# Row sums, row statistics, tap diagonals and tile turns put elsewhere in a two-layer decoder trunk

## What was changed

The diagonal of a tap step is built two steps after its own instead of in it, and is numbered by step. In both mixers the turn of the last tile but one stands behind the last tile's four blocks and no longer ahead of its fourth. In the query stage VectorE sums tile i + 2 while tile i is multiplied (before: tile i + 1), the passes of the norm of tile i + 1 move one block earlier, and so does the narrowing. In the last stage the second sum also yields the row's total (`accum_out`), ScalarE makes from it the negative mean and then the sum of squares about it (`Square` with a bias, `accum_out`, the squares themselves into PSUM), and the root; `bn_stats` and `bn_aggr` go. There the sum of tile i + 1 stands ahead of the norm's passes of tile i, and the rows have four buffers for three.

```diff
--- before.py
+++ after.py
@@ -175,7 +175,7 @@
     d_hr, d_hw = ring("d_hr", 3), ring("d_hw", 2)
     d_w, d_wc, d_xg, d_y = ring("d_w", NSLOT), ring("d_wc", NSLOT), ring("d_xg", NXG), ring("d_y", NY)
     d_wkv, d_wq, d_ch, d_ya, d_yb = count("d_wkv"), ring("d_wq", 4), ring("d_ch", 2), count("d_ya"), count("d_yb")
-    d_fh, d_fy, d_fo = ring("d_fh", 3), ring("d_fy", 3), ring("d_fo", 3)
+    d_fh, d_fy, d_fo = ring("d_fh", 4), ring("d_fy", 3), ring("d_fo", 4)
 
     PSA = nc.alloc_psum_tensor("ps", [128, 4096], F32)
     PS = [PSA[:, 512 * i:512 * (i + 1)] for i in range(8)]
@@ -353,7 +353,7 @@
 
         g = 4 * j + fq
         pe.wait_ge(v_cv.h, v_cv.at('y', j))
-        pe.wait_ge(v_cv.h, v_cv.at('diag', j, fq))
+        pe.wait_ge(v_cv.h, v_cv.at('diag', g))
         if g >= 2:
             pe.wait_ge(a_cv.h, a_cv.at('z', g - 2))
         PC = PS[4 + g % 2]
@@ -432,6 +432,15 @@
             act_z(NJ - 1, fq)
         act_square(NJ - 1)
 
+    def dve_diag(g):
+
+        if g == 0:
+            dve.wait_ge(d_tap.h, 16)
+        if g >= NPH:
+            dve.wait_ge(p_cv.h, p_cv.at('taps', g - NPH))
+        dve.tensor_tensor(out=diag[g % NPH][:].rearrange("p s a b -> p (s a) b"), in0=cbv('eye').unsqueeze(1).broadcast_to([128, NSH * NPH, 32]),
+                          in1=wtap[:, g, :].unsqueeze(2).broadcast_to([128, NSH * NPH, 32]), op=ALU.mult).then_inc(v_cv.h, v_cv.up('diag', g))
+
     def dve_conv():
         for i in range(2):
             dve.memset(yb[i][:, :, 0:8], 0.0).then_inc(v_cv.h, v_cv.up('pad', i))
@@ -451,13 +460,10 @@
             if ph == NPH - 1:
                 dve.wait_ge(v_cv.h, v_cv.n)
                 dve.tensor_tensor(out=y[:, :, 12:52], in0=y[:, :, 12:52], in1=cbv('padmask').unsqueeze(1).broadcast_to([128, NPH, 40]), op=ALU.mult).then_inc(v_cv.h, v_cv.up('y', j))
-
-            if q == 0:
-                dve.wait_ge(d_tap.h, 16)
-            if j > 0:
-                dve.wait_ge(p_cv.h, p_cv.at('taps', 4 * (j - 1) + ph))
-            dve.tensor_tensor(out=diag[ph][:].rearrange("p s a b -> p (s a) b"), in0=cbv('eye').unsqueeze(1).broadcast_to([128, NSH * NPH, 32]),
-                              in1=wtap[:, 4 * j + ph, :].unsqueeze(2).broadcast_to([128, NSH * NPH, 32]), op=ALU.mult).then_inc(v_cv.h, v_cv.up('diag', j, ph))
+            if q >= 2:
+                dve_diag(q - 2)
+        dve_diag(len(STEPS) - 2)
+        dve_diag(len(STEPS) - 1)
 
     def pool_conv():
         for j in range(1, NJ):
@@ -629,7 +635,7 @@
                         logits_rows(i - 2)
                     if l == 0:
                         pe_spread(i + 2)
-                if q == 3 and i > 0:
+                if q == 3 and 0 < i < last:
                     turn(i - 1)
                 if i > 0:
                     pe.wait_ge(v_mx.h, v_mx.at('sum', l, i - 1, q))
@@ -638,6 +644,8 @@
                 for kc in range(NJ):
                     m = pe.matmul(P[0:n, :], lhsT=lhs(kc, i, c0, n), rhs=w[:, kc, q * 512:(q + 1) * 512], start=False, stop=(kc == NJ - 1))
                 m.then_inc(p_mx.h, p_mx.up('block', l, i, q))
+            if i == last:
+                turn(i - 1)
             if i > 0:
                 logits(i - 1)
         logits_rows(last - 1)
@@ -1512,8 +1520,9 @@
                     if i + 1 < NQ:
                         if b == 1:
                             root(i + 1)
+                        if b == 2:
+                            narrow(i + 1)
                         if b == 3:
-                            narrow(i + 1)
                             turned(i + 1)
         out(NQ - 1)
 
@@ -1593,35 +1602,42 @@
             v.tensor_tensor(out=qrow[:, 0:nh, 0:8], in0=rc[:, 0:nh, 0, :], in1=rsn[:, 0:nh, 1, :], op=ALU.subtract).then_inc(s.h, s.up())
             v.tensor_tensor(out=qrow[:, 0:nh, 8:16], in0=rc[:, 0:nh, 1, :], in1=rsn[:, 0:nh, 0, :], op=ALU.add).then_inc(s.h, s.up('rope', i))
 
-        sum_a(0)
-        sum_b(0)
+        def total(i):
+            if i < NQ:
+                sum_a(i)
+                sum_b(i)
+
+        total(0)
         stats(0)
         centre(0)
         scale(0)
         zero(0)
+        total(1)
         for i in range(NQ):
             nx = i + 1 < NQ
-            if nx:
-                sum_a(i + 1)
-                sum_b(i + 1)
             take(i, 0)
             if NBLK[i] == 1:
+                stats(i + 1)
+                centre(i + 1)
+                scale(i + 1)
+                zero(i + 1)
+                rope(i, 4)
+                total(i + 2)
+            else:
                 if nx:
                     stats(i + 1)
                     centre(i + 1)
+                take(i, 1)
+                if nx:
                     scale(i + 1)
-                    zero(i + 1)
-            else:
-                for b in range(1, 5):
-                    if nx:
-                        if b == 1:
-                            stats(i + 1)
-                        if b == 2:
-                            centre(i + 1)
-                        if b == 3:
-                            scale(i + 1)
-                    take(i, b)
-            rope(i, 4 if NBLK[i] == 1 else 36)
+                take(i, 2)
+                if i + 2 < NQ:
+                    sum_a(i + 2)
+                take(i, 3)
+                if i + 2 < NQ:
+                    sum_b(i + 2)
+                take(i, 4)
+                rope(i, 36)
 
     def sp_query():
         ys_done(sp, 0)
@@ -1862,7 +1878,7 @@
 
     gf = sb("gam_ffn1", [128, D], P0 + SLOTB)
     bf = sb("bet_ffn1", [128, D], P0 + SLOTB + 8192)
-    fh = [sb(f"fh{k}", [128, D], P0 + 2 * SLOTB + k * 8192) for k in range(3)]
+    fh = [sb(f"fh{k}", [128, D], P0 + (2 * SLOTB + k * 8192 if k < 3 else 16384)) for k in range(4)]
     fy = [[sb(f"fy{'ab'[k]}{i}", [128, D], (P0, P0 + 3 * SLOTB, XS)[i] + 8192 * k) for k in range(2)] for i in range(3)]
     NF = len(TILES1)
 
@@ -1871,9 +1887,9 @@
             if i == 0:
                 for k in range(3):
                     sp.wait_ge(d_hr[k].h, d_hr[k].n)
-            if i >= 3:
-                sp.wait_ge(d_fo[i % 3].h, d_fo[i % 3].at('o', i - 3))
-            sp.dma_start(out=fh[i % 3][:, :], in_=hres[2][i * 128:(i + 1) * 128, :]).then_inc(d_fh[i % 3].h, d_fh[i % 3].up('h', i, by=16))
+            if i >= 4:
+                sp.wait_ge(d_fo[i % 4].h, d_fo[i % 4].at('o', i - 4))
+            sp.dma_start(out=fh[i % 4][:, :], in_=hres[2][i * 128:(i + 1) * 128, :]).then_inc(d_fh[i % 4].h, d_fh[i % 4].up('h', i, by=16))
 
     def sp_final():
         def load_y(i):
@@ -1890,30 +1906,48 @@
             sp_load_h(i + 2)
             load_y(i + 2)
             sp.wait_ge(v_fn.h, v_fn.at('ln', i))
-            sp.dma_start(out=out_d[i * 128:(i + 1) * 128, :], in_=fh[i % 3][:, :]).then_inc(d_fo[i % 3].h, d_fo[i % 3].up('o', i, by=16))
-        for k in range(3):
+            sp.dma_start(out=out_d[i * 128:(i + 1) * 128, :], in_=fh[i % 4][:, :]).then_inc(d_fo[i % 4].h, d_fo[i % 4].up('o', i, by=16))
+        for k in range(4):
             sp.wait_ge(d_fo[k].h, d_fo[k].n)
 
     def dve_final():
         v, s = dve, v_fn
         v.wait_ge(v_ex.h, v_ex.n)
+
+        def total(i):
+            if i < NF:
+                r = fh[i % 4]
+                st, mv, sd, rs = lnw[i % 3]
+                v.wait_ge(d_fh[i % 4].h, d_fh[i % 4].at('h', i))
+                v.wait_ge(d_fy[i % 3].h, d_fy[i % 3].at('y', i))
+                v.scalar_tensor_tensor(out=r[:, :], in0=r[:, :], scalar=ALPHA, in1=fy[i % 3][0][:, :], op0=ALU.mult, op1=ALU.add).then_inc(s.h, s.up())
+                v.wait_ge(s.h, s.n)
+                v.scalar_tensor_tensor(out=r[:, :], in0=r[:, :], scalar=1.0, in1=fy[i % 3][1][:, :], op0=ALU.mult, op1=ALU.add, accum_out=mv[:, 0:1]).then_inc(s.h, s.up('sum', i))
+
+        total(0)
         for i in range(NF):
-            r = fh[i % 3]
-            v.wait_ge(d_fh[i % 3].h, d_fh[i % 3].at('h', i))
-            v.wait_ge(d_fy[i % 3].h, d_fy[i % 3].at('y', i))
-            v.scalar_tensor_tensor(out=r[:, :], in0=r[:, :], scalar=ALPHA, in1=fy[i % 3][0][:, :], op0=ALU.mult, op1=ALU.add).then_inc(s.h, s.up())
-            v.wait_ge(s.h, s.n)
-            v.tensor_tensor(out=r[:, :], in0=r[:, :], in1=fy[i % 3][1][:, :], op=ALU.add).then_inc(s.h, s.up('sum', i))
+            r = fh[i % 4]
+            st, mv, sd, rs = lnw[i % 3]
+            total(i + 1)
+            v.wait_ge(a_fn.h, a_fn.at('sd', i))
+            v.reciprocal(out=rs[:, :], in_=sd[:, :]).then_inc(s.h, s.up())
             if i == 0:
                 v.wait_ge(d_gam.h, d_gam.at('ffn1'))
                 v.wait_ge(d_bet.h, d_bet.at('ffn1'))
-            dve_norm_rows(v, s, r, 128, i, gf, bf, a_fn, a_fn.at('sd', i), (i,))
+            v.scalar_tensor_tensor(out=r[:, :], in0=r[:, :], scalar=st[:, 0, 0:1], in1=gf[:, :], op0=ALU.add, op1=ALU.mult).then_inc(s.h, s.up())
+            v.wait_ge(s.h, s.n)
```

(10 more changed lines are left out.)

## The program it belongs to

```python
def layer_norm(x, g, b):
    mu = jnp.mean(x, axis=-1, keepdims=True)
    var = jnp.mean(jnp.square(x - mu), axis=-1, keepdims=True)
    return (x - mu) * lax.rsqrt(var + LN_EPS) * g + b

def conformer_conv(h, w_in, b_in, w_dw, b_dw, ln_g, ln_b, w_out, b_out):
    u = h @ w_in + b_in                                   # (L, 2D), D = 2048
    y = u[..., :d] * jax.nn.sigmoid(u[..., d:])           # GLU
    y = causal depthwise convolution of y, 31 taps, + b_dw
    y = jax.nn.silu(layer_norm(y, ln_g, ln_b))
    return y @ w_out + b_out

# layer 0: mix = conformer_conv(h); layer 1: mix = attention (window 128, sinks, 32 heads, 4 kv heads)
for layer in range(2):
    if layer == 1:
        q = rope_partial((h @ w_q + b_q).reshape(B, L, 32, 64), pos)
        mix = swa_with_sinks(q, k_sh, v_sh, sinks) .reshape(B, L, D) @ w_o + b_o
    h = layer_norm(ALPHA * h + mix, ln_mix_g[layer], ln_mix_b[layer])
    ffn = hier_moe(h, ...)                 # top-1 of 4 groups, top-2 of its 8 experts, FF = 256
    h = layer_norm(ALPHA * h + ffn, ln_ffn_g[layer], ln_ffn_b[layer])
    if layer == 0:
        k_sh = rope_partial((h @ w_k + b_k).reshape(B, L, 4, 64), pos)
        v_sh = (h @ w_v + b_v).reshape(B, L, 4, 64)
return h[:, 16:]                           # 8192 rows; the 16 meta tokens are dropped
```

## Baseline

| what | value |
|---|---|
| time, median of 3 runs | 2796.55 us (2685.54 to 2829.69) |
| profiled execution | 2679.19 us, span of its slowest core 2678.1 us |
| granted TensorE clock, by core | 0.822 to 0.837 |
| busy: PE, DVE, ACT, POOL | 1750.2, 1110.7, 804.9, 446.2 us |
| chain that ended last | PE 44%, DMA 32%, DVE 9%, issue 6% |
| costliest steps of the chain | weights of the experts (DMA wex<-w) 21%, expert matmuls L1185 8%, mixer matmuls L639 7%, query matmuls L1402 6% |
| DMA over the span | 483.04 MB, mean 180 GB/s; 236 and 248 GB/s in the last two of 40 slices |

### Its profile

One profiled execution on the slowest core, in us unless ns is written; L12 is line 12 of the kernel. 1 busy time (PEld: TensorE's weight loads), 2 busy tenths in 40 slices (PEclk: granted clock), 3 DMA queues, 4 the chain that ended last, 5 costly groups with the idle time before them and its releaser, 6 DMA issues.

```text
span 2678.1 us, 41420 instructions; the slowest of 8 cores (2642.5 to 2678.1 us)
## 1 busy us (share of the span) xinstructions
PE 1750.2 (65%) x15873; PEld 1205.8 (45%) x15873; DVE 1110.7 (41%) x1691; ACT 804.9 (30%) x1283; POOL 446.2 (17%) x542
## 2 busy tenths in 40 slices
PE   4999997996555565654259887799554555566310
PEld 3777773554444454543224334354343444455310
DVE  2666665774511222221255547443531112122169
ACT  1455556652111222221123337311121222222110
POOL 1000000002232333341000000000232323232000
PEclk8999998998677887887669987799777778888665
DMA  8799876766999999999887759999799899999666
GB/s 128 115 139 146 109 114 141 168 163 138 200 202 209 210 199 205 202 200 191 192 231 194 213 104 152 124 181 223 143 204 210 197 204 200 203 204 187 188 236 248
DMA packets 98529, 483.04 MB, mean 180 GB/s; under 512 B 41161, under 2 KB 41161, under 8 KB 49586
## 3 DMA queue, kind: packets, MB, share of 16 engines
q0 software_dynamic: 75664, 305.16, 67.2%
q1 hardware_dynamic: 22674, 175.24, 19.6%
HBM read 892.23 MB, written 195.80 MB: 406 GB/s over the span
## 4 chain that ended last, share of the span: by engine, by line
PE 44%; DMA 32%; DVE 9%; issue 6%; another core or an unknown queue 5%; ACT 4%; POOL 1%; DVEq 0%; ACTq 0%; SPq 0%; POOLq 0%
DMA wex<-w 21%; PE ps L1185 8%; PE ps L639 7%; PE ps L1402 6%; PE ps L388 5%; PE ps L392 4%; PE ps L1194 3%; PE ps L361 3%; DMA wex<-wbf 2%; PE ps L605 2%; DMA hrow<-hbt 2%; DMA hres<-rt 1%; DMA ysc<-y,g_idst 1%; DVE lnst L695 1%
## 5 line engine op out<-in xcount | busy, mean ns | idle before, releaser
L1185 PE MATMUL ps<-xT,wex 128*128 128x128 bf16 x6208 | 422.5, 237 | 444.3 <-DMA wex<-w 384.5
L1185 PEld LDWEIGHTS ps<-xT,wex 128*128 128x128 bf16 x6208 | 412.5, 107 | 474.7 <-issue 459.8
L1239 DVE TENSOR_TENSOR hid<-ps,sa 128x256 bf16<-128x256 f32 x97 | 41.2, 424 | 835.1 <-ACT sa L1214 809.5
L1214 ACT ACTIVATE sa<-ps 128x256 f32<-128x256 f32 x97 | 37.2, 383 | 813.0 <-PE ps L1185 813.0
L1276 POOL DMA_INDIRECT ysc<-y,g_idst x97 | 99.1, 1022 | 783.2 <-DVE y L1247 745.8
L1194 PE MATMUL ps<-wex,hid 128*128 128x512 bf16 x776 | 183.0, 378 | 50.5 <-DVE hid L1239 50.5
L448 DVE SCALAR_TENSOR_TENSOR yb<-ps,cf_sb,sg 32x300 bf16<-32x300 f32 x256 | 134.8, 526 | 140.7 <-ACT sg L426 137.9
L1247 DVE TENSOR_SCALAR y<-ps,g_gate 128x512 f32<-128x512 f32 x194 | 144.9, 750 | 92.9 <-PE ps L1194 70.9
L388 PE MATMUL ps<-hT,wsl 128*128 128x300 bf16 x1024 | 147.9, 300 | 20.9 <-DVE hT L306 14.4
L1222 ACT ACTIVATE y<-ps,g_gate 128x512 f32<-128x512 f32 x194 | 132.5, 687 | 74.8 <-PE ps L1194 62.2
L392 PE MATMUL ps<-hT,wsl 128*128 128x300 bf16 x1024 | 141.1, 291 | 0.0
(11 more groups left out here) (231 smaller groups left out, 2495.9 us busy)
## 6 DMA issues: line engine op xcount, KB each, us to landing
wex<-w POOLq DMA_DIRECT2D x144, 1024.0 KB, 34.1
wbf<-w POOLq DMA_DIRECT2D x48, 1024.0 KB, 17.7
wex<-wbf SPq DMA_DIRECT2D x16, 3072.0 KB, 21.9
wsl<-win POOLq DMA_DIRECT2D x16, 1024.0 KB, 14.1
hres<-rt SPq DMA_DIRECT2D x16, 1024.0 KB, 11.4
cq_h<-hres SPq DMA_DIRECT2D x9, 1024.0 KB, 9.0
cq_ya<-ysc SPq DMA_DIRECT2D x9, 1024.0 KB, 5.3
cq_yb<-ysc SPq DMA_DIRECT2D x9, 1024.0 KB, 8.4
```

What stands on the lines that cost most here:

```text
L1185: m = pe.matmul(PH[:, c:c + 128], lhsT=w13[:, kc, c:c + 128], rhs=xT[l][i % 2][:, kc, :], start=(kc == 0), stop=(kc == NJ - 1))
```

## Timing with the edit

Change in run time: -1.5%.

The changed kernel takes 2650.62 us (median of 4 runs, 2638.15 to 2787.6), the kernel before 2743.47 us in the 4 runs now on record (2685.54 to 2829.69). Both spreads hold runs in which some cores got a lower clock; among the undisturbed runs alone the ratio is 0.9845, with a 95% interval of 0.9802 to 0.9887. Of some 2688 us that is about 42 us less (30 to 53), a change within 2%. The profiled execution took 2653.83 us.

What follows compares the result with a forecast made beforehand. Expert stages paced by weight transfers, query stage by TensorE, last stage by VectorE; 16 + 14 + 4 + 4 = 38 us off the profiled 2679.19 us gives about 2642, set at 2648 for possible expert-stage losses; range 2625 to 2775 us.

Steps and rivals of the forecast that it cites:

- one term nearly three times too large: Last stage: VectorE's 12.4 us per tile falls to 9.5, a tile takes about 10.6 us with its loads, 14 us saved.
- half of the extra time between two blocks: Query stage, fourth to fifth block of a row tile: half of the 3.8 us extra goes, seven times, 13 us.
- 3 us for these: Query stage: some fifth blocks run at 5.23 instead of 3.56 us after the idle time; about 3 us come back.
- 16 us in all: Query stage: 13 us of idle time ahead of fifth blocks plus about 3 us from slow fifth blocks.
- the same formula: Last stage, time per tile: (10.4 + 9.5)/2, landing time and VectorE's work, and a little for denser traffic, about 10.6 us.
- the strongest way to a slower kernel: Last stage's loads take over 16 us, crowded with stores, and convolution tap matmuls wait 0.5 us in 64 steps: near 2700 us.
- forecast at 4 us: Convolution: VectorE stood still for the tap transfer, landed at 41.9 us; building diagonals two steps later frees this, 4 us.
- The forecast's fear: Convolution: later diagonals make its tap matmuls wait 0.5 us in each of 64 steps, part of the way to 2700 us.
- forecast at 2 us each: Mixers: the turn of the tile before moves from ahead of the last block into idle time behind it, 2 us, twice.
- the 6 us taken off for losses in the expert stages: Expert stages, paced by weight transfers: part of the gain may be lost there, so 2648 instead of about 2642 us.
- the forecast's own chances: Whole kernel: faster by over 2% 0.22, within 2% 0.72, slower by over 2% 0.06.

## Looking back

### Why the direction was right and one term nearly three times too large

**The main cause** is the query stage. The change makes it 18.4 us shorter, and with this part alone the kernel took 0.9925 of the time (0.9897 to 0.9953), 20 us less, about half of the whole gain of 42 us (ratio 0.9845). The mechanism was forecast: ScalarE narrows the next tile's rows ahead of evicting the fourth block, and TensorE's transposes stop waiting for it. Seven waits of 2.73 us became waits of 0.4 to 1.3 us, most of them 0.98 us (19.1 to 6.6 us in all on one core), 12.5 us. The forecast had 13, half of the extra time between two blocks; it gave no reason for the half, so the closeness is luck. The rest, 6 us, is blocks behind such a wait. The one measured ran at a mean granted clock of 0.68, partly at the lower level of 1.2 GHz, and took 5.4 us, against 3.6 us at 1.00, the level of 2.4 GHz. There were three or four slow ones per core before, none or one after. The forecast had 3 us for these, about two of them, and so 16 us in all. Both halves of the edit are needed: with the narrowing put back and the sums left two tiles ahead the stage took 241.9 us again (241.6 before), and with the narrowing moved and the sums left in place it took 233.5 us against 222.6. The trace before shows why. The norm's last pass ended at 1480.28 us, just as the fourth block did, at 1480.41 us. So putting the narrowing ahead of the eviction saves only the eviction's half microsecond, and having the rows earlier saves nothing while the narrowing stands behind an eviction that waits for the block.

**The last stage was the step that failed.** The forecast had 14 us: VectorE's work per tile falls from 12.4 to 9.5 us, and the time per tile becomes the mean of the 9.5 us and a landing time of 10.4 us, with a little for denser traffic, 10.6 us. The change gave 5.2 us (median of the differences by core, which go from 0 to 12 us; the medians of the stage are 100.3 and 97.6 us). VectorE's work did fall as forecast, but it then waited 12.8 to 24.2 us between tiles for rows to land. The mis-sized number is the landing time. It was read where VectorE took 12.4 us per tile and every load had two tiles of lead. (The forecast said that a tile's loads are issued once the tile two before it is finished; in both kernels it is the tile three before. Its sum stays the same.) In the changed kernel the last of a tile's three loads takes 15.4 us to land on the core measured, and by the same formula (15.4 + 9.5)/2 is 12.4 us per tile, no gain: that is what this core shows, at 100.0 us. On the two fastest cores it lands after 12.1 and 12.2 us, the formula gives some 87 us for eight tiles, and they took 89.2 and 88.6 us. So the form of the sum holds and its landing time was too short. The forecast had named landings of over 16 us as the strongest way to a slower kernel; with 12.1 to 15.9 us by core this came near.

Two runs say what the shortfall is made of. With all loads issued a tile earlier, with the same bytes, the stage took 90.7 us; with five of its 1 MB loads left out it took 86.6 us. So both the lead and the rate of the transfers bound the stage. The earlier loads are worth 5 to 7 us, as the change's own last stage took 95.4, 96.4 and 97.6 us in three executions. What is left above the two fastest cores, 9 to 14 us on the other six with the loads earlier, goes with the rate: their loads took longer for the same bytes. The two effects overlap and can't be added up exactly.

Why the rate differs between cores stays open. The Trainium skill, HBM Reference, section Specifications (TRN2), says that two cores share one memory domain's bandwidth, about 358 GB/s each when both stream and about 425 GB/s for one alone. The traces agree in part. Rates over 40 equal slices, in GB/s, and the mean, on core 5 of the changed kernel, 2546 to 2646 us:

```profile
GB/s 315 315 308 298 331 292 170 203 236 298 344 210 370 288 275 328 295 419 308 262 285 318 390 357 272 223 364 338 413 285 223 331 318 423 262 0 0 0 262 157
DMA packets 3815, 27.72 MB, mean 277 GB/s; under 512 B 432, under 2 KB 432, under 8 KB 432
```

and on core 0 of the same execution, 2560 to 2650 us, where the stage took 89.2 us against core 5's 100.0:

```profile
GB/s 371 262 328 317 302 397 124 291 259 255 386 441 397 422 437 419 371 51 371 251 426 408 448 411 379 430 430 226 346 306 426 426 430 346 0 0 0 117 350 58
DMA packets 3841, 27.93 MB, mean 310 GB/s; under 512 B 432, under 2 KB 432, under 8 KB 432
```

Core 5 stays near 300 GB/s for most of the stage, with single slices up to 423; core 0 passes 400 GB/s in most slices from the second quarter to the stage's end, with up to 448 in one. No run here kept the other core of a pair silent, so that sharing is the cause is argued and not shown.

**The convolution** was forecast at 4 us and gave 5.3. VectorE stood 4.1 us for the taps and then built the diagonal in 1.36 us, ahead of copies of transposed rows that TensorE waited for. Core 6 before, VectorE in order of time:

```profile
35.72 2.14 DVE L448 SCALAR_TENSOR_TENSOR yb<-ps,cf_sb,sg 32x300 bf16<-32x300 f32 x4 [12.79 <-ACT sg L426]
41.95 1.36 DVE L459 TENSOR_TENSOR diag<-cb_sb,wtap 128x1152 bf16<-128x1152 bf16 x1 [4.09 <-DMA wtap<-wtap]
43.34 1.29 DVE L306 COPY hT<-ps 128x1024 bf16<-128x1024 bf16 x2
```

In the changed kernel the copies start at 38.13 us on the same core, 5.2 us earlier. With only the first two diagonals built later, the convolution ended 2.3 us earlier and not 5.3, so this cause is shown for the first steps (6 us at the second step in both) and only argued for the whole. The forecast's fear, that later diagonals would make the tap matmuls wait in every step, did not come true: from step 4 on the two kernels keep the same pace (a lead of 4.2 to 4.3 us up to the last step).

**The mixers** were forecast at 2 us each and gave 1.3 and 0.4 us with the routing behind them. The last block does end earlier (2.6 us in mixer 0), but the time from there to the last tile's router logits grew by 1.8 us. ScalarE takes the last tile's root only after it has copied the turned rows and logits of the tile before, and these now come later with respect to the last block. VectorE on core 6 of the changed kernel waits for that root, where it waited for nothing before:

```profile
634.54 2.35 DVE L707 SCALAR_TENSOR_TENSOR rt<-rt,lnmv,gam_mix 128x2048 f32<-128x2048 f32 x1
638.51 0.16 DVE L709 RECIPROCAL lnrs<-lnsd 128x1 f32<-128x1 f32 x1 [1.62 <-ACT lnsd L690]
```

**The total.** The forecast was 2648 us, 31 us below the profiled execution of before (a ratio of 0.988), and the kernel fell by 42 us (30 to 53, ratio 0.9845). That the two are so near is in part luck, as misses cancel. Against the traces the last stage was put 9 us too high and the mixers 2 us too high, the query stage 2 us and the convolution 1 us too low, and the 6 us taken off for losses in the expert stages were not called for: with the query part alone, 18.4 us won in its stage came out as 20 us (13 to 28) at the end. The base failed as well. Set beside the median of 2796.55 us that was known then, 2648 us reads as a fall of 149 us or 5.3%, and the change doesn't give that. It doesn't fit the forecast's own chances either, which put 0.72 on a change within 2%, and that is what came. The forecast should have said that its 31 us stand on the profiled execution of 2679.19 us when it named one number. The spans of the profiled executions fell by 35.7 us (median of the cores), and the stages forecast to change add up to 5.3 + 1.3 + 18.4 + 0.4 + 5.2 = 31 us of it. What the timed runs show beyond that is inside their interval and isn't assigned to a cause.

### What to carry to other kernels

Where an engine evicts results and also prepares the next tile's input, look at what stands ahead of the preparation in its program: with the input ready early, one eviction in the wrong place cost 1.7 us per tile here, and making the input earlier bought nothing until that order changed as well. When compute per tile shrinks in a stage that streams its rows, size the new period with the landing time under the new load, and check how far ahead the loads are issued: taking work off the engine here shortened the lead of its own loads. Moving work behind the last block of a stage is free only if nobody in the tail, here ScalarE's root, stands in line behind it.

### What the runs showed of the hardware

A wait of 2.73 us ahead of 1 us of transposes was followed by a slow block in about every second tile (mean granted clock 0.68 where it was measured). With the same wait at 2.18 us one or two blocks per core were slow and with 0.98 us none or one, so seven times half a microsecond of idle time, about 4 us, came with nearly as much again in clock. On core 6 the landing time of a 1 MB load in the last stage rose from 10.4 to 15.4 us when its consumer became faster. On core 5 it was 15.1 us there and 21.8 us when all loads were issued a tile earlier, while the stage itself went from 100.0 to 92.8 us: a longer landing was no loss, as the lead grew with it.
